# A hybrid decoder block on eight cores: output and down projections in groups of 512 columns instead of 256

**Trace summary.** The page is one execution under the profiler, slowest core; times in us unless marked ns, Lnnn a source line. Parts: engine busy times, 40 slices in busy tenths (PEclk is TensorE's granted clock), DMA queues, the critical chain, the costliest instruction groups (busy, mean ns, idle before and its releaser), DMA issues.

```text
span 2937.4 us, 54792 instructions; the slowest of 8 cores (2930.0 to 2937.4 us)
## 1 busy us (share of the span) xinstructions
PE 2704.9 (92%) x20544; PEld 1919.6 (65%) x20544; DVE 1552.1 (53%) x2720; ACT 727.6 (25%) x1682; POOL 419.4 (14%) x427
## 2 busy tenths in 40 slices
PE   2978898899999999999979889989999999999993
PEld 1645577667867866866844334866686686687683
DVE  0466646465355255355775665546535544544566
ACT  1633312521022022022135332152202202202212
POOL 2300003410010010010252000141001001001005
PEclk9998899999999999999989999989999999999997
DMA  9532261553543543443776323635354344344432
GB/s 175 88 55 44 44 157 32 105 83 59 94 72 62 91 74 64 86 85 62 140 177 118 58 37 72 145 76 95 58 91 79 59 85 81 66 78 87 73 60 115
DMA packets 73235, 248.19 MB, mean 84 GB/s; under 512 B 7314, under 2 KB 23826, under 8 KB 67858
## 3 DMA queue, kind: packets, MB, share of 16 engines
q0 software_dynamic: 51728, 199.95, 40.8%
q1 hardware_dynamic: 21252, 44.74, 4.5%
HBM read 427.81 MB, written 16.78 MB: 151 GB/s over the span
## 4 chain that ended last, share of the span: by engine, by line
PE 78%; DVE 8%; issue 5%; ACT 5%; DMA 3%; POOL 1%; DVEq 0%; POOLq 0%; ACTq 0%
PE ps L388 52%; PE ps L534 16%; PE ps L502 5%; PE ps L524 2%; ACT arena L560 2%; DMA arena<-x 2%; ACT arena L578 1%; DVE arena L771 1%; DVE arena L721 1%; DVE ps L719 1%; DVE arena L741 1%; DVE arena L819 1%; DVE arena L765 1%; ACT arena L655 1%; PE ps L468 1%
## 5 line engine op out<-in xcount | busy, mean ns | idle before, releaser
L388 PE MATMUL ps<-arena 128*128 128x342 bf16 (+3 forms) x11088 | 1730.1, 318 | 73.4 <-DMA arena<-x 54.7
L388 PEld LDWEIGHTS ps<-arena 128*128 128x128 bf16 x11088 | 1076.1, 98 | 707.2 <-issue 105.4
L534 PE MATMUL ps<-arena 128*128 128x256 bf16 x4928 | 549.3, 275 | 24.4 <-DVE arena L895 22.1
L534 PEld LDWEIGHTS ps<-arena 128*128 128x128 bf16 x4928 | 484.3, 99 | 89.1 <-issue 28.8
L607 ACT ACTIVATE arena<-ps 128x342 f32<-128x342 f32 x528 | 237.4, 453 | 1211.2 <-PE ps L388 1211.0
L870 DVE TENSOR_SCALAR arena<-arena 128x1024 f32<-128x1024 f32 x176 | 132.0, 750 | 545.3 <-ACT arena L607 544.7
L895 DVE TENSOR_TENSOR arena<-arena,ps 128x256 f32<-128x256 f32 x384 | 157.5, 417 | 194.1 <-PE ps L534 180.0
L502 PE MATMUL ps<-arena 128*128 128x256 bf16 (+1 forms) x2176 | 247.9, 277 | 2.5 <-DVE arena L831 2.1
L925 POOL DMA_DIRECT2D arena<-w_up x176 | 117.0, 666 | 906.2 <-PE ps L388 673.5
L876 DVE SCALAR_TENSOR_TENSOR arena<-arena 128x1024 f32<-128x1024 f32 x176 | 226.0, 1284 | 19.2 <-DVE arena L873 0.9
L502 PEld LDWEIGHTS ps<-arena 128*128 128x128 bf16 (+1 forms) x2176 | 213.0, 99 | 35.4 <-issue 5.8
(11 more groups left out here) (73 smaller groups left out, 1232.0 us busy)
## 6 DMA issues: line engine op xcount, KB each, us to landing
arena<-w_up POOLq DMA_DIRECT2D x176, 512.0 KB, 7.1
arena<-w_down POOLq DMA_DIRECT2D x64, 704.0 KB, 7.2
arena<-w_in POOLq DMA_DIRECT2D x68, 512.0 KB, 6.8
arena<-xtm SPq DMA_DIRECT2D x16, 1024.0 KB, 21.7
arena<-w_out POOLq DMA_DIRECT2D x16, 1024.0 KB, 10.5
out<-arena SPq DMA_DIRECT2D x16, 1024.0 KB, 3.9
arena<-ln SPq DMA_DIRECT2D x8, 1024.0 KB, 12.2
arena<-x POOLq DMA_DIRECT2D x8, 577.0 KB, 32.4
```

The lines of the kernel that those rows point to most:

```text
L388: ins = pe.matmul(ps[:, b, 0:n], w[:, kc, :], src[:, kc, t0:t0 + n], start=(kc == 0), stop=(kc == KC - 1))
L534: ins = pe.matmul(ps[:, b, 0:NW], hT[cq][:, r * 128:(r + 1) * 128], w[:, cq, :], start=(cq == 0), stop=(cq == CQ - 1))
```

**Timings so far.**

| what | before |
|---|---|
| time, median of 3 runs | 2942.34 us (2938.62 to 3308.32) |
| the profiled execution's own time | 2939.0 us |
| its span, slowest core | 2937.4 us (cores 2930.0 to 2937.4) |
| PE busy | 2704.9 us, 92% |
| DVE busy | 1552.1 us, 53% |
| ACT busy | 727.6 us, 25% |
| POOL busy | 419.4 us, 14% |
| chain that ended last | PE 78%, DVE 8%, issue 5%, ACT 5%, DMA 3% |
| mean granted clock of TensorE | 0.973 to 0.974 |

**Task.**

```python
D_MODEL, SEQ, BATCH, D_FF = 2048, 8192, 2, 5632
WINDOW, HEAD_DIM, N_Q_HEADS, N_KV_HEADS = 128, 64, 16, 2
...
    proj = jnp.einsum("bsd,de->bse", x, w_in[l])
    q, k, v, gate_b, gate_c, h = jnp.split(proj, split_pts, axis=-1)
    ...
    attn = sliding_window_gqa(q, k, v, attn_sinks[l])
    conv = gate_b * causal_depthwise_conv(gate_c * h, short_conv_w[l])
    mix = jnp.concatenate([attn, conv], axis=-1)
    y = jnp.einsum("bsm,md->bsd", mix, w_out[l])
    x = layer_norm(DEEPNORM_ALPHA * x + y, ln1_g[l], ln1_b[l])
    u = jnp.einsum("bsd,df->bsf", x, ffn_w_up[l])
    u = causal_depthwise_conv(u, ffn_conv_w[l])
    a, g = jnp.split(u, 2, axis=-1)
    y = jnp.einsum("bsf,fd->bsd", jax.nn.silu(a) * g, ffn_w_down[l])
    x = layer_norm(DEEPNORM_ALPHA * x + y, ln2_g[l], ln2_b[l])
```

**Modification.** NW becomes 512 and ND 4: a tile is 128 rows by 512 columns, a weight block of the output projection has [16, 512] elements a partition (16 KB in bfloat16) and one of the down projection [11, 512]. Each block takes four places of the ring, beginning at a multiple of four, so that the ring holds two of them; places that the alignment skips stay unused. Row order: column groups 0 and 1 for all rows, then groups 2 and 3 for the first four row blocks (all of group 2, then all of group 3), then both for one row block after the other. The region xp is gone: x of all four column groups is loaded to z after attention. The gain of a finished row block follows the next tile, where it followed the next tile of group 4. The positions of casts, transposes and weight loads are adapted. The host lays out w_out and w_down by NW and ND.

```diff
--- before.py
+++ after.py
@@ -20,7 +20,7 @@
     def __init__(self):
         self.D, self.KC, self.F = 2048, 16, 5632
         self.T, self.NU, self.NB = 1024, 2, 8
-        self.NW, self.ND = 256, 8
+        self.NW, self.ND = 512, 4
         self.FCH, self.FQ, self.CQ = 44, 4, 11
         self.BATCH, self.SEQ, self.NCORES = 2, 8192, 8
         self.alpha = 2.0 ** 0.25
@@ -171,7 +171,6 @@
         swp = [view(base["H"] + 8192 + 2048 * i, F32, [512]) for i in range(2)]
         rt0 = [view(base["H"] + 12288 + 2048 * i, F32, [512]) for i in range(2)]
         xb = [view(base["H"] + 4096 * i, BF16, [D]) for i in range(2)]
-        xp = view(base["H"] + 8192, F32, [NB, NW])
         z = view(base["Z"], F32, [NB, D])
         za = Alloc(base["Z"], Z)
         qrot = za.get(BF16, [8, MW])
@@ -221,7 +220,6 @@
         x_in = [signal("x_in%d" % i, 16) for i in range(KC // 2)]
         tab_in = [signal("tab_in%d" % i, 16) for i in range(2)]
         w_in_slot = [signal("w_in_slot%d" % i, 16) for i in range(NHS)]
-        xp_in = signal("xp_in", 16)
         zh_in = signal("zh_in", 16)
         z_in = [signal("z_in%d" % i, 16) for i in range(ND)]
         lnp_in = [signal("lnp_in%d" % i, 16) for i in range(2)]
@@ -285,10 +283,10 @@
         def row_tail(rows, behind):
 
 
-            order = [(n, r) for n in range(4) for r in rows]
-            order += [(n, r) for r in rows[:2] for n in range(4, ND - 1)] + [(ND - 1, r) for r in rows[:2]]
-            order += [(n, r) for r in rows[2:len(rows) - behind] for n in range(4, ND)]
-            return order + [(n, r) for n in range(4, ND) for r in rows[len(rows) - behind:] if behind]
+            order = [(n, r) for n in range(2) for r in rows]
+            order += [(n, r) for n in range(2, ND) for r in rows[:4]]
+            order += [(n, r) for r in rows[4:len(rows) - behind] for n in range(2, ND)]
+            return order + [(n, r) for n in range(2, ND) for r in rows[len(rows) - behind:] if behind]
 
         def out_order(u):
 
@@ -297,9 +295,9 @@
             after = {}
             for k in range(2, len(rows) - 2):
                 after["wo", ND - 1, rows[k]] = [("cast", 0, rows[k - 2])] + [("T", 0, rows[k - 3])] * (k > 2)
-            after["wo", 4, rows[-1]] = [("cast", 0, rows[-4]), ("T", 0, rows[-5])]
-            after["wo", 5, rows[-1]] = [("cast", 0, rows[-3])]
-            after["wo", 6, rows[-1]] = [("T", 0, rows[-4])]
+            after["wo", 2, rows[-2]] = [("cast", 0, rows[-4])]
+            after["wo", 2, rows[-1]] = [("T", 0, rows[-5]), ("cast", 0, rows[-3])]
+            after["wo", ND - 1, rows[-2]] = [("T", 0, rows[-4])]
             return [x for item in order for x in [item] + after.get(item, [])]
 
         def up_order(u):
@@ -331,8 +329,7 @@
         pos = [0]
 
         def place(key, src, shape, halves, last_group):
-            if halves == 2 and pos[0] % 2:
-                pos[0] += 1
+            pos[0] = -(-pos[0] // halves) * halves
             slot = pos[0] % NHS
             pos[0] += halves
             wplan[key] = (slot, shape)
@@ -349,13 +346,13 @@
                 for k, name in enumerate(("C", "H", "B")):
                     place((u, name, cc), win_d[10 + 3 * cc + k], [KC, 128], 1, (u, name, cc, len(CT[u]) - 1))
             for n in range(ND):
-                place((u, "wo", n), wout_d[n], [KC, NW], 2, (u, "wo", n, NB - 1))
+                place((u, "wo", n), wout_d[n], [KC, NW], 4, (u, "wo", n, NB - 1))
             for q in range(FQ):
                 for ch in range(q * CQ, (q + 1) * CQ):
                     for h in range(2):
                         place((u, "up", ch, h), wup_d[ch, h], [KC, 128], 1, (u, "up", ch, len(FT) - 1, h))
                 for n in range(ND):
-                    place((u, "dn", q, n), wdn_d[q, n], [CQ, NW], 2, (u, "dn", q, n, NB - 1))
+                    place((u, "dn", q, n), wdn_d[q, n], [CQ, NW], 4, (u, "dn", q, n, NB - 1))
 
         def landed(eng, key):
 
@@ -830,7 +827,6 @@
                         b = landed(dve, (u, "B", a, t))
                         dve.tensor_tensor(out=mixT[:, 8 + a, t0 - 254:t0 - 254 + n], in0=ps[:, b, 0:n],
                                           in1=cacc[a % 2][:, t0 - 254:t0 - 254 + n], op=ALU.mult).then_inc(free[b], 1)
-                dve.wait_ge(xp_in.s, xp_in.at(u))
                 if u == 0:
                     dve.wait_ge(zh_in.s, zh_in.at(u))
                 for i in range(2):
@@ -840,18 +836,16 @@
                     if kind != "wo":
                         continue
                     nr = 2 if r == HALO else 128
-                    if n and r != HALO:
+                    if r != HALO:
                         dve.wait_ge(z_in[n].s, z_in[n].at(u))
                     b = landed(dve, (u, "wo", n, r))
                     zs = zrow(r)[:, n * NW:(n + 1) * NW]
-                    src = xp[:, r, :] if n == 0 and r != HALO else zs
-                    dve.scalar_tensor_tensor(out=zs, in0=src, scalar=c.alpha, in1=ps[0:nr, b, 0:NW], op0=ALU.mult,
+                    dve.scalar_tensor_tensor(out=zs, in0=zs, scalar=c.alpha, in1=ps[0:nr, b, 0:NW], op0=ALU.mult,
                                              op1=ALU.add).then_inc(free[b], 1)
                     statistics(u, key, r, n, (u, "wo", n, r))
-                    if n == 4:
-                        for k in waiting:
-                            gain(u, key, k)
-                        waiting = []
+                    for k in waiting:
+                        gain(u, key, k)
+                    waiting = []
                     if n == ND - 1:
                         moments(u, key, r)
                         waiting.append(r)
@@ -963,19 +956,19 @@
                     pool.wait_ge(lnp_in[i].s, lnp_in[i].at((u, 1)))
                 for kind, n, r in out_order(u):
                     if kind == "wo" and n == ND - 1:
-                        shift(u, (u, 1), r, (u, "wo", 5, NB - 1) if r == NB - 3 else (u, "wo", n, r))
+                        shift(u, (u, 1), r, (u, "wo", 2, NB - 1) if r == NB - 3 else (u, "wo", n, r))
                 feed((u, "up", FCH - 1, len(FT) - 1, 1))
                 if u + 1 < NU:
                     landed(pool, (u, "up", FCH - 1, len(FT) - 1, 1))
                     for k2 in range(KC // 2):
-                        if 2 <= k2 < 6:
-                            feed((u, "dn", FQ - 1, k2 - 2, NB - 1))
+                        if k2 in (2, 5):
+                            feed((u, "dn", FQ - 1, k2 // 5, NB - 1))
                         load_x(u + 1, k2)
                 for i in range(2):
                     pool.wait_ge(lnp_in[i].s, lnp_in[i].at((u, 2)))
                 for n, r in down_order(u, FQ - 1):
                     if n == ND - 1:
-                        shift(u, (u, 2), r, (u, "dn", FQ - 1, 5, NB - 1) if r == NB - 3 and u + 1 < NU else (u, "dn", FQ - 1, n, r))
+                        shift(u, (u, 2), r, (u, "dn", FQ - 1, 2, NB - 1) if r == NB - 3 and u + 1 < NU else (u, "dn", FQ - 1, n, r))
 
         @block.sync
         def _(sp):
@@ -994,14 +987,12 @@
                 sp.dma_start(out=ln_g, in_=ln_d[0]).then_inc(lnp_in[0].s, lnp_in[0].up((u, 1)))
                 sp.dma_start(out=ln_b, in_=ln_d[1]).then_inc(lnp_in[1].s, lnp_in[1].up((u, 1)))
                 x_rows = xtm_d[u].rearrange("(r p) d -> p r d", p=128)
-                sp.wait_ge(rot.s, rot.at((u, "q", 7, len(QT[u]) - 1)))
-                sp.dma_start(out=xp, in_=x_rows[:, :, 0:NW]).then_inc(xp_in.s, xp_in.up(u))
                 landed(sp, (u, "O", len(STEPS[u]) - 1))
                 for t in range(len(BT[u])):
                     taken(sp, (u, "B", 7, t))
                 if u == 0:
                     sp.dma_start(out=zh, in_=xh_d).then_inc(zh_in.s, zh_in.up(u))
-                for n in range(1, ND):
+                for n in range(ND):
                     sp.dma_start(out=z[:, :, n * NW:(n + 1) * NW], in_=x_rows[:, :, n * NW:(n + 1) * NW]).then_inc(
                         z_in[n].s, z_in[n].up(u))
                 sp.wait_ge(shifted.s, shifted.at(((u, 1), NB - 1)))
```

**Estimate beforehand.** TensorE was taken to bound the kernel (78% of the chain that ended last), the rest mostly layer norm chains at four row tails. 2942 - 10 - 4 + 8 + 5 + 2 = 2943, leaned to 2940 us, range 2918 to 2960.

**Outcome.** Change in run time: +1.2%.

| what | after |
|---|---|
| ratio to the kernel before | 1.0116, 95% interval 1.0083 to 1.0149 |
| the profiled execution's own time | 2973.22 us |
| its span, slowest core | 2971.7 us (cores 2953.1 to 2971.7) |
| PE busy | 2688.8 us, 90% |
| DVE, ACT, POOL busy | 1527.6, 730.2, 384.7 us |

A forecast was written before the change was run, and what follows sets the result against it.

The forecast's parts named there:

- Fewer, longer additions and statistics: Row tails, where VectorE and its hand-overs set the pace: save about 1 us a row block, 4 us at the end.
- Half of the matmuls: Output and down projections: long matmuls replace pairs of short ones, 14 us saved, 10 counted as row tails are not TensorE-bound.
- Late blocks, 13 us in all: Projection weights: first w_out block stalls 5 us in unit 0, 3 in unit 1; fourth blocks about 2 us, four times.
- the stalls would be partly hidden in the tails: Fourth weight blocks, output and down projections: stalls of about 2 us each, four times, partly hidden in tails, say 5 us.
- Up weights 2 us late: After the output projection: the first up weights start later, costing 2 us.
- The strongest risk named: Long blocks late in every quarter (eight times 3 us), output projection held up 10 us each time: 2985 us; chance of slower 0.03.
- x straight to z: Output projection: loading x straight to z costs nothing, as its eight PSUM banks give TensorE over 25 us.

The follow-up runs named there:

- short loads: Changed kernel with the loads of the first and fourth w_out blocks and the last down projection's fourth block cut to about half their bytes; ratio 1.0093.

**Why the prediction was wrong.**

The prediction was 2940 us, no measurable difference, with a range of 2918 to 2960. Measured was 1.0116 of the kernel before (1.0083 to 1.0149), 2973.22 us in the profiled execution. The slowest core took 2971.7 us instead of 2937.4.

The main cause is the row tails, the end of each output and last down projection, where layer norm goes row block by row block. The change finishes four row blocks together instead of two and puts each gain (the multiplication with layer norm's gain) behind the next tile; together this made the slowest core 25.0 us slower. The weight blocks of 512 columns still came late, since only two of them fit into the ring, which cost another 21.5 us. Half of the matmuls won 12.2 us. The steps between four kernels show it: 2937.4 us before; 2925.2 with the tiles of 512 columns, but the late loads cut to half and the order and gains as before; 2950.2 with the late loads cut to half alone; 2971.7 with the whole change. In the second of these TensorE still waited 10.9 us for blocks and in the third not at all, so the row tails' part is if anything more than the difference.

**The step that failed** is what the sum gave the row tails: it booked a gain of 4 us from shorter work on VectorE, and nothing for the new row order and the new place of the gains. The runs showed +25.0 us in its place, and nothing of the 4 us. The next two errors are smaller: late blocks were sized at 13 us and cost the slowest core 21.5. One by one:

- **"Fewer, longer additions and statistics should save about 1 us a row block, 4 us at the end": wrong in its mechanism.** I had taken the gap between two row blocks as work of VectorE. It is a loop over three engines: gain 2.29 us, shift (the addition of layer norm's bias) on GpSimd 4.50 us, a product of one number a partition on VectorE, normalise on ScalarE 2.09 us. The product reads two tensors from SBUF and did not finish before the shift was over (3.57 us; a reciprocal of the same size with one tensor took 0.16 us during the same shift). The pace was 9.24 us a row block before and after; with longer tiles VectorE only came to that product earlier and spent up to 3.57 us in it instead of 0.71. With the row order and gains as before and short loads, the last tail took 127.0 us, where it was 126.1. With the product written so that it reads one tensor and a scalar operand, it took 0.21 us, the pace fell to 7.49 us and the changed kernel from 1.0116 to 0.9941 of the kernel before (0.9930 to 0.9952). The Trainium skill says why, in "SBUF — State Buffer", section "Who interferes with whom": a VectorE instruction with two SBUF inputs takes its second through the read interface that it shares with GpSimd, and against a GpSimd instruction that reads SBUF whichever came second waits for the whole of the first. By that rule, the trace agrees: additions of tiles, which have one input in PSUM, were not held (0.67 to 0.69 us, also those of the same operation as the product), and statistics, with one SBUF input, neither (0.69 us).
- **The place of the gains was not priced at all.** Before, the gain came only after a tile of the fifth of eight column groups, so the first two finished row blocks were normalised 2.8 us apart, and the first shift began after that. In the change a gain and its shift come between them, and each row block waits for the shift of the last. The last tail grew by 3.9 us from first to last normalise (60.8 to 64.7 us). Moved alone in the kernel before, the gains made it 1.0083 times as long (1.0065 to 1.0101), 22.7 us on the slowest core.
- **The row order was in the diff and not in the sum.** The first row block of a last down projection is done after 16 + 4 + 1 = 21 tiles of 512 columns, where it was after 39 tiles of 256. That is 21 x 11 x 0.216 = 49.9 us instead of 39 x 11 x 0.109 = 46.8. As every later row block follows at the pace of the loop, all of the tail moves by it. With the 3.9 us of the gains this makes 7.0 of the 8.4 us that the last tail lost; without late blocks it lost 6.8. In the kernel before, with the gains moved, finishing four row blocks together (45 tiles instead of 39) made the last tail 7.1 us longer, as 6 x 11 x 0.109 = 7.2 says, and the slowest core 34.4 us slower.
- **Half of the matmuls, 14 us, of which 10 counted: right.** The three quarters without a row tail took 687.9 us a unit instead of 690.9, in both units, which is the 6 us that the sum has for them, and 12.2 us remained in all. The weight loads of TensorE fell too (busy 1535.6 us instead of 1919.6); no run separates them from the matmuls.
- **Late blocks, 13 us in all: right for a typical core, too small for the slowest.** The blocks landed in 17.2 and 9.9 us, where 15 to 17 and 11 to 13 were estimated; the first block held TensorE up for 5.7 us in unit 0 of the slowest core, as said, and not in unit 1, where 3 us were expected. The median core lost 14 us (2948.4 to 2962.5). But the kernel's time is that of its slowest core, and the late loads spread the cores from 4.4 us (with short loads) to 18.6; that core lost 21.5 us. Its waits for blocks are 14.1 us of them; besides, its matmuls ran longer at the lower clock level (busy 661.9 us in two stages at granted clocks of 0.95 and 0.92, where the slowest core with short loads had 646.3 us at 0.96 and 0.93). Why that core more than others stays open. The other idea, that the stalls would be partly hidden in the tails, was wrong: a block that comes late there delays the first row block, and so the whole tail. With two row blocks first and full loads, where the cover is only two tiles, TensorE waited 22.0 us for w_out and 14.8 us for w_down, and the kernel was no better than 1.0087 (1.0057 to 1.0117).
- **Up weights 2 us late: not seen.** TensorE did not wait for w_up on any core. The strongest risk named, late blocks in every quarter, did not come either: the quarters without a row tail became shorter.
- **The wait for the first weight of unit 1**, 10.6 us before and 32.9 us after, was missed. GpSimd issues this load after the shift of the fifth row block, so it inherits whatever delays the chain of row blocks: the load went out at 1495.07 us before and at 1520.41 us after. It is not a loss besides the others but the way in which unit 0's last tail delays TensorE. Counted from the first tile of that down projection, TensorE ended its own part after 83.3 us instead of 95.7, but could begin unit 1 only after 116.1 us instead of 106.3 (slowest cores), and the stage from there to the next output projection lost 8.9 us in all.
- **x straight to z: free, as said.** VectorE's first addition waited 11.7 us for x in unit 0 and 22.9 in unit 1, but TensorE waited at no time for an addition of the output projection to free its PSUM bank.

**What to carry to other kernels.**

Before pricing a change in a tail of layer norms or other per-row work, follow one row from one engine to the next and find which instruction closes the loop; work that fits beside the loop is worth nothing, and the moment at which the first row is finished moves everything behind it. Look for small instructions with a duration out of proportion: one number a partition in 3.6 us is a wait, and here one edited line was worth about 50 us to the changed kernel (2973.22 to 2921.67), where half of the matmuls had won 12.2. Larger blocks in a ring of the same size mean fewer of them ahead, so price the order of work that this forces, not only the longer landing.

**What the runs showed of the hardware.**

- A VectorE instruction that multiplies one number a partition and has two tensors in SBUF took up to 3.57 us (median 1.99 us, core 2 of the changed kernel) beside a 4.5 us addition on GpSimd, ending 0.02 us after it, and up to 6.17 us with two row blocks first; the same product with one tensor and a scalar operand took 0.20 to 0.22 us. The profile books the hold as busy time of VectorE, not as a wait.
- Matmuls in one piece of the chain: 215.8 ns for 512 columns, 109.3 and 110.7 ns for 256 columns, at a granted clock of 1.00. After TensorE had waited 5.73 us for a weight block, the next ones of 512 columns came up to 427 ns apart, for 4.2 us.
- A w_out block of 1024 KB landed in 10.5 us and one of 2048 KB in 17.2; a w_down block of 704 KB in 7.2 and one of 1408 KB in 9.9 (medians, sizes as written to SBUF). Twice the bytes took 1.64 and 1.38 times as long.
